# Expert weight loads of a mixture-of-experts step: the fourth load into the work area, ten places for 48 loads, one fill matmul fewer in two waits

## What was changed

Load 3 (the fourth) goes to a new place, `front`, the first 4096 columns of the work area. They hold the input of the output projection until `wout_used` is 8 and the activations of the expert pairs later. Load 3 is issued last of the first eleven loads, after a wait for `wout_used` 8; VectorE's gating of the first pair now also waits until load 3 has been used. The other loads up to 47 go round the ten places, so load 11 waits for load 0 to be used, 12 for 1, 13 for 2, 14 for 4, and so on. The step to eight places, and with it the load of the norm's scale, moves from load 24 to load 48. The third and fourth pair are written out beside the first two, and the loop over pairs starts after them. Two runs of fill matmuls lose one each (12 to 11, 5 to 4). Two semaphores, `wr_scaled` and `cast_ready`, become one, `tables_ready`.

```diff
@@ -117,9 +117,12 @@
 
 
 WIDE = 10
-EXTRA = (2, 3)
-WIDE_SLOT = {0: 4, 1: 5, 4: 6, 5: 7, 6: 0, 7: 1, 8: 2, 9: 3}
-ORDER = (6, 7, 0, 1, 2, 3, 4, 5)
+WIDE_ROUNDS = 2
+WIDE_LOADS = 2 * PAIR_LOADS * WIDE_ROUNDS
+FRONT = 3
+EXTRA = (5, 6)
+WIDE_SLOT = {0: 4, 1: 5, 2: 6, 3: 7, 4: 0, 7: 1, 8: 2, 9: 3}
+ORDER = (1, 2, 3, 4, 5, 6, 7, 0)
 
 
 def trunk_slot(n):
@@ -127,23 +130,29 @@
     return (n + HALF - 1) % HALF
 
 
+def wide_turn(n):
+
+    return n - (n > FRONT)
+
+
 def ring_place(n):
 
     slot = ORDER[n % RING]
-    return slot, n // RING + (slot in (WIDE_SLOT[0], WIDE_SLOT[1]))
+    uses = sum(1 for m in range(WIDE_LOADS - 1) if WIDE_SLOT.get(m % WIDE) == slot)
+    return slot, n // RING + 1 + uses - 3 * WIDE_ROUNDS
...
@@ -275,6 +284,7 @@
         extra1, o = at(MOE, [1, SLOT])
         extra0, o = at(o, [1, SLOT])
         extra = (extra0[:, 0, :], extra1[:, 0, :])
+        front = area[:, 0:SLOT]
         extra_full = (s.extra_full0, s.extra_full1)
         norm_b, norm_t, junk = extra0[:, 0, 0:D], extra0[:, 0, D:D + NB], extra1[:, 0, :]
         parts = h_tok[:, :, :].rearrange("p a d -> p (a d)").bitcast(BF16).rearrange("p (t i d) -> p t i d", t=2, i=3)
@@ -391,23 +401,29 @@
             eng.wait_ge(s.bias_step, 5)
             eng.wait_ge(s.rnn_gated, 4)
             eng.wait_ge(s.staged, 2)
-            for n in range(2 * PAIR_LOADS):
-                pos = n % WIDE
-                if pos in EXTRA:
+            start = [n for n in range(WIDE + 1) if n != FRONT] + [FRONT]
+            for n in start + list(range(WIDE + 1, WIDE_LOADS)):
+                pos = wide_turn(n) % WIDE
+                if n == FRONT:
+                    dst, full = front, s.front_full
+
+                    eng.wait_ge(s.wout_used, KB)
+                elif pos in EXTRA:
                     dst, full = extra[EXTRA.index(pos)], extra_full[EXTRA.index(pos)]
                 else:
                     dst, full = ring[:, WIDE_SLOT[pos], :], ring_full[WIDE_SLOT[pos]]
-                if n >= WIDE:
-
-                    eng.wait_ge(s.ring_used, n - WIDE + 1)
-                elif pos not in EXTRA and WIDE_SLOT[pos] < RING // 2:
+                if n > WIDE:
+                    before = n - WIDE - 1 if n - WIDE - 1 < FRONT else n - WIDE
+
+                    eng.wait_ge(s.ring_used, before + 1)
+                elif n != FRONT and pos not in EXTRA and WIDE_SLOT[pos] < RING // 2:
 
                     eng.wait_ge(s.wout_used, 2 * WIDE_SLOT[pos] + 2)
-                expert_dma(n // PAIR_LOADS, n, dst, full)
+                expert_dma(n // PAIR_LOADS, n % (2 * PAIR_LOADS), dst, full)
             for n in range(2 * PAIR_LOADS):
                 slot = ring_place(n)[0]
-                eng.wait_ge(s.ring_used, 2 * PAIR_LOADS + n - (WIDE if n < RING else RING) + 1)
-                expert_dma(2 + n // PAIR_LOADS, n, ring[:, slot, :], ring_full[slot])
+                eng.wait_ge(s.ring_used, WIDE_LOADS + n - (WIDE if n < RING else RING) + 1)
+                expert_dma(2 * WIDE_ROUNDS + n // PAIR_LOADS, n, ring[:, slot, :], ring_full[slot])
                 if n == RING:
 
                     scale = norm_final.rearrange("(o d) -> o d", o=1)
@@ -415,7 +431,7 @@
                     for half in range(2):
                         eng.dma_start(norm_t[64 * half:64 * half + 64, :],
                                       scale[:, NB * half:NB * (half + 1)].to_broadcast([64, NB])).then_inc(s.fnorm_loaded, 16)
-            with eng.Fori(2, PAIRS // 2) as it:
+            with eng.Fori(WIDE_ROUNDS + 1, PAIRS // 2) as it:
                 for n in range(2 * PAIR_LOADS):
                     slot = ring_place(n)[0]
                     eng.wait_ge(s.ring_used, 2 * PAIR_LOADS * it + (n - RING + 1))
...
@@ -1068,8 +1084,8 @@
 
 
             eng.wait_ge(s.x2_ready, 2 * KB)
-            keep_warm(12, bank[0])
-            eng.wait_ge(s.cast_ready, 3)
+            keep_warm(11, bank[0])
+            eng.wait_ge(s.tables_ready, 3)
             eng.wait_ge(s.bias_step, 5)
             eng.wait_ge(s.split_copy, 6 * (KB - 1) + 2)
             biases(0, 4, 0)
@@ -1148,13 +1164,19 @@
             def full(u, i, it):
 
                 n = PAIR_LOADS * u + i
-                if isinstance(it, int) and it == 0:
-                    pos, turn = n % WIDE, n // WIDE
+                if isinstance(it, int) and it < WIDE_ROUNDS:
+                    n += 2 * PAIR_LOADS * it
+                    if n == FRONT:
+                        eng.wait_ge(s.front_full, 16)
+                        return front
+                    turn, pos = divmod(wide_turn(n), WIDE)
                     if pos in EXTRA:
                         eng.wait_ge(extra_full[EXTRA.index(pos)], 16 * (turn + 1))
                         return extra[EXTRA.index(pos)]
-                    eng.wait_ge(ring_full[WIDE_SLOT[pos]], 16 * (turn + 1))
-                    return ring[:, WIDE_SLOT[pos], :]
+                    slot = WIDE_SLOT[pos]
+                    past = sum(1 for m in range(wide_turn(n)) if m % WIDE == pos)
+                    eng.wait_ge(ring_full[slot], 16 * (past + 1))
+                    return ring[:, slot, :]
                 slot, turn = ring_place(n)
                 eng.wait_ge(ring_full[slot], 48 * it + 16 * turn)
                 return ring[:, slot, :]
@@ -1164,7 +1186,7 @@
 
                 if first:
 
-                    keep_warm(5, bank[7])
+                    keep_warm(4, bank[7])
                     slot_rows(q, 5)
                     gather(q, (0, 1), 6).then_inc(s.first_gather, 1)
                     gather(q, (2, 3), 7).then_inc(s.gather_done, 1)
@@ -1229,8 +1251,9 @@
                         gather_half(q + 1, i - 1)
 
             pair(0, 0, 0, 0, True, first=True)
-            pair(1, 1, 0, 1, True)
-            with eng.Fori(1, PAIRS // 2 - 1) as it:
+            for q in range(1, 2 * WIDE_ROUNDS):
+                pair(q, q % 2, q // 2, q, True)
+            with eng.Fori(WIDE_ROUNDS, PAIRS // 2 - 1) as it:
                 for u in range(2):
                     pair(2 * it + u, u, it, 2 * it + u, True)
             pair(PAIRS - 2, 0, PAIRS // 2 - 1, PAIRS - 2, True)
...
@@ -1669,6 +1692,7 @@
             eng.memset(gw_t[:, NT:2 * P + 64], 0.0)
             weight_hots(0, 0, 0, False)
             one_hots(1, 1, 1, first, False)
+            eng.wait_ge(s.ring_used, FRONT + 1)
             gating(0)
             xe_scale(1, 1)
             one_hots(2, 0, 2, first, True)
```

More of the change, by code:

```diff
@@ L119 @@
 WIDE = 10
-EXTRA = (2, 3)
-WIDE_SLOT = {0: 4, 1: 5, 4: 6, 5: 7, 6: 0, 7: 1, 8: 2, 9: 3}
-ORDER = (6, 7, 0, 1, 2, 3, 4, 5)
+WIDE_ROUNDS = 2
[4 more added lines that the diff above has]
+ORDER = (1, 2, 3, 4, 5, 6, 7, 0)
 def trunk_slot(n):
     return (n + HALF - 1) % HALF
+def wide_turn(n):
+    return n - (n > FRONT)
 def ring_place(n):
     slot = ORDER[n % RING]
-    return slot, n // RING + (slot in (WIDE_SLOT[0], WIDE_SLOT[1]))
+    uses = sum(1 for m in range(WIDE_LOADS - 1) if WIDE_SLOT.get(m % WIDE) == slot)
+    return slot, n // RING + 1 + uses - 3 * WIDE_ROUNDS
 SEMS = """
 head_loaded0 head_loaded1 xr_loaded x_loaded consts_loaded tables_loaded rows_loaded state_loaded wgate_loaded keys_loaded bias_loaded
-extra_full0 extra_full1 fnorm_loaded router_loaded cache_loaded newkv_loaded zeroed consts_set squares sumsq rp_step half_full1 half_full2 half_full3 rrow_done rrow_ready xe_ready
-wr_scaled first_gather first_ready root rstd_ready xn_a xn_v sq_done sq_add sum_done y_scaled inv_ready h_ready kv_evac gates_sig proj_done
+extra_full0 extra_full1 front_full fnorm_loaded router_loaded cache_loaded newkv_loaded zeroed consts_set squares sumsq rp_step half_full1 half_full2 half_full3 rrow_done rrow_ready xe_ready
+first_gather first_ready root rstd_ready xn_a xn_v sq_done sq_add sum_done y_scaled inv_ready h_ready kv_evac gates_sig proj_done
 proj_evac xr_ready kv_tr kvtok_ready kd_tr kd_ready conv_step conv_ready sp_exp
@@ L145 @@
 x_biased x_negmax x_sink_exp x_exp x_scaled attn_gated wout_used final_added x2_ready
-split_copy split_sub h2_tr logits_done negtop top_exp selb_ready rank_done flag_ready cast_ready gather_oh weight_oh
+split_copy split_sub h2_tr logits_done negtop top_exp selb_ready rank_done flag_ready tables_ready gather_oh weight_oh
 gather_done xt_ready up_done glu_ready lin_ready sig_ready gated_ready y_ready ytr_done yt_ready gwt_tr
@@ L1047, in logits @@
                 if m == 0:
-                    eng.wait_ge(s.wr_scaled, 1)
+                    eng.wait_ge(s.tables_ready, 4)
                     eng.wait_ge(s.pv_evac, KB)
@@ L1365, in _ @@
             eng.wait_ge(s.tables_loaded, 32)
-            eng.tensor_copy(tri[:, :], msk(C_TRI, P + TRIO)).then_inc(s.cast_ready, 1)
-            eng.tensor_copy(pick[:, :], masks[0:3 * E_N, C_SEL - C_KEEP:C_SEL - C_KEEP + E_N]).then_inc(s.cast_ready, 1)
-            eng.wait_ge(s.cast_ready, 2)
+            eng.tensor_copy(tri[:, :], msk(C_TRI, P + TRIO)).then_inc(s.tables_ready, 1)
```

(6 more changed lines are left out.)

## The computation

```python
def merge_branches(y_rnn, y_attn, g_rnn, g_attn, w_out):
    m = jnp.concatenate([jax.nn.sigmoid(g_rnn) * y_rnn, jax.nn.sigmoid(g_attn) * y_attn], axis=-1)
    return m @ w_out

def moe(h, w_router, b_router, w_up, b_up, w_down, b_down):
    logits = (t @ w_router + b_router).astype(jnp.float32)
    top_v, top_i = lax.top_k(logits, TOP_K)          # TOP_K = 4 of 32 experts
    wts = jax.nn.softmax(top_v, axis=-1)
    ...
    def run(args):
        xb, e = args
        z = xb @ w_up[e] + b_up[e]                   # 1024 x 2048
        x_glu = jnp.minimum(z[:, ::2], SWIGLU_LIMIT)
        x_lin = jnp.clip(z[:, 1::2], -SWIGLU_LIMIT, SWIGLU_LIMIT)
        y = x_glu * jax.nn.sigmoid(SWIGLU_ALPHA * x_glu) * (x_lin + 1.0)
        return y @ w_down[e] + b_down[e]             # 1024 x 1024
```

## The kernel as it stood

| | before |
|---|---|
| time, median of 3 | 1160.83 us (1160.62 to 1162.13) |
| profiled execution | 1160.91 us, span 1159.1 us |
| TensorE matmuls busy | 1117.6 us (96%) |
| VectorE, ScalarE busy | 306.4 us, 229.8 us |
| granted TensorE clock, mean | 0.999 |
| DMA | 438.64 MB, mean 378 GB/s |
| expert matmuls, up (L1188) | 1984 records, mean 598 ns, idle before them 19.4 us, ended by DMA of in_w_up |
| expert matmuls, down (L1223) | 992 records, mean 598 ns, idle before them 10.4 us, ended by DMA of in_w_down |
| chain that ended last | PE 56%, DMA 37% |

### Its profile

One profiled execution on the slowest core, in us unless ns is written; L12 is line 12 of the kernel. 1 busy time (PEld: TensorE's weight loads), 2 busy tenths in 40 slices (PEclk: granted clock), 3 DMA queues, 4 the chain that ended last, 5 costly groups with the idle time before them and its releaser, 6 DMA issues.

```text
span 1159.1 us, 15004 instructions
## 1 busy us (share of the span) xinstructions
PE 1117.6 (96%) x5789; PEld 496.5 (43%) x5789; DVE 306.4 (26%) x767; ACT 229.8 (20%) x642; POOL 34.0 (3%) x69
## 2 busy tenths in 40 slices
PE   9999999999999999999999999999999999999996
PEld 6687788844343333333333332333232323232322
DVE  6665552031122121312121212121212121212023
ACT  4563453421020101011111111111010101010103
POOL 0200012210000000000000000000000000000000
PEclk9999999999999999999999999999999999999999
DMA  9743537879999999999999999999999999999995
GB/s 350 277 156 111 158 111 309 349 293 428 425 427 403 427 422 430 429 427 424 430 429 428 425 430 427 429 424 430 427 430 425 428 429 429 425 427 429 427 424 230
DMA packets 42113, 438.64 MB, mean 378 GB/s; under 512 B 6881, under 2 KB 9201, under 8 KB 11233
## 3 DMA queue, kind: packets, MB, share of 16 engines
q1 hardware_dynamic: 41448, 436.43, 90.7%
q10 hardware_dynamic: 624, 1.68, 0.4%
HBM read 436.79 MB, written 2.41 MB: 379 GB/s over the span
## 4 chain that ended last, share of the span: by engine, by line
PE 56%; DMA 37%; DVE 2%; SPq 2%; ACT 2%; issue 1%; DVEq 0%; ACTq 0%
DMA ring<-in_w_up 21%; PE bank L1188 18%; DMA ring<-in_w_down 15%; PE bank L1223 12%; PE bank L981 8%; PE bank L1026 5%; PE bank L1131 2%; PE bank L1110 2%; PE bank L1060 1%; SPq L384 1%; PE bank L1144 1%; SPq L386 1%; PE bank L962 1%; PE bank L849 1%; PE bank L1107 0%
## 5 line engine op out<-in xcount | busy, mean ns | idle before, releaser
L1188 PE MATMUL bank<-ring,area 128*64 128x512 f32 x1984 | 451.2, 598 | 19.4 <-DMA ring<-in_w_up 19.4
L1188 PEld LDWEIGHTS bank<-ring,area 128*64 128x64 f32 x1984 | 132.8, 136 | 311.0 <-issue 241.5
L1223 PE MATMUL bank<-ring,area 128*64 128x512 f32 x992 | 227.4, 598 | 10.4 <-DMA ring<-in_w_down 10.4
L720 ACT ACTIVATE area<-area 128x256 f32<-128x256 f32 x64 | 26.7, 418 | 519.8 <-DVE area L1610 519.8
L1598 DVE TENSOR_TENSOR x_tok<-x_tok,bank 128x512 f32<-128x512 f32 x60 | 41.3, 688 | 328.9 <-PE bank L1131 328.9
L1223 PEld LDWEIGHTS bank<-ring,area 128*64 128x64 f32 x992 | 67.7, 136 | 130.2 <-issue 113.6
L981 PE MATMUL bank<-ring 128*128 128x264 f32 (+1 forms) x512 | 121.7, 393 | 0.0
L981 PEld LDWEIGHTS bank<-ring 128*128 128x128 f32 x512 | 95.2, 190 | 21.4 <-issue 4.1
L1635 DVE TENSOR_TENSOR area<-area 128x1024 f32<-128x1024 f32 x15 | 18.4, 1226 | 231.4 <-ACT area L730 231.4
L1131 PE MATMUL bank<-area 128*128 128x512 f32 x128 | 71.7, 643 | 0.8 <-ACT area L712 0.8
L1026 PE MATMUL bank<-area,ring 128*128 128x264 f32 x256 | 59.0, 389 | 0.0
(11 more groups left out here) (258 smaller groups left out, 656.0 us busy)
## 6 DMA issues: line engine op xcount, KB each, us to landing
ring<-in_w_up SPq DMA_DIRECT2D x124, 2048.0 KB, 34.4
ring<-in_w_down SPq DMA_DIRECT2D x40, 2048.0 KB, 34.4
ring<-in_w_down SPq DMA_DIRECT2D x44, 1024.0 KB, 33.0
ring<-in_w_in SPq DMA_DIRECT2D x16, 1024.0 KB, 8.9
ring<-in_w_out SPq DMA_DIRECT2D x8, 1024.0 KB, 4.9
area<-in_w_up SPq DMA_DIRECT2D x4, 2048.0 KB, 15.0
area<-in_w_down SPq DMA_DIRECT2D x4, 1024.0 KB, 17.0
area<-in_x_cols SPq DMA_DIRECT2D x1, 1056.0 KB, 9.9
```

Source lines behind the costliest of these rows:

```text
L720: act(sig[:, n % 2, :], glu[:, n % 2, :], ACT.Sigmoid, scale=ALPHA).then_inc(s.sig_ready, 1)
L1188: m = mm(bank[2 * h + n][64 * e:64 * e + 64, :], xe[:, k, 64 * e:64 * e + 64], w[:, kk, e, NB * n:NB * (n + 1)], start=False, stop=(k == K ...
L1223: m = mm(bank[4 + c][64 * e:64 * e + 64, :], y_t[:, 4 * half + f, 64 * e:64 * e + 64], w[:, f, e, :], start=False, stop=(half == 1 and f = ...
```

## Expected

The prediction took the stream of expert weights to set the end, so only a shorter pause of it helps: -4.9 + 0.9 - 0.3 = -4.3 us, giving 1156.5 us, range 1155.0 to 1158.6.

## On the chip

Run time stayed within half a per cent, down by 0.16%.

| | before | changed |
|---|---|---|
| median, us (16 runs each) | 1161.54 (1160.62 to 1162.68) | 1159.45 (1158.72 to 1161.00) |
| ratio | 1 | 0.9984, 95% interval 0.9978 to 0.9991 |
| profiled execution | 1160.91, span 1159.1 | 1159.22, span 1157.4 |
| expert matmuls, idle ended by DMA | 19.4 and 10.4 us | 18.6 and 9.2 us |

The change gives about 2 us, half of the 4.3 us that were forecast. It lies outside the range, on the slow side. The forecast of 1156.5 us was counted from the first median of the kernel before, 1160.83 us; with 16 runs that median is 1161.54 us, so 0.7 us of the distance to 1159.45 us is the starting point, and 2.2 us are the gain.

The account below looks back on a forecast made before the run.

Parts of the forecast that it names:

- the code of the third and fourth pair: TensorE's expert pairs: writing them out was claimed to cost nothing on this path.
- What bounds the kernel: Expert matmuls, 900 to 1100 us: the weight stream at 428 GB/s sets the end; TensorE, busy 189.14 of 200 us, waits.
- The fourth load in the idle area: Routing pause, about 237.4 to 244.9 us: an eleventh place lets one more load run there, -4.9 us.
- the missed place: After three refills, about 259.6 us: the fourth load's place is not refilled, so the next load waits, +0.9 us.
- The fills: Routing: two fill matmuls fewer bring the first use forward by at most 0.46 us, counted as 0.3 us.
- The later step to eight places: Load 48: TensorE has gained enough by then for eight places to do, so no pause is expected.
- The rival with the clock: Routing: fewer fills lower the granted clock, first expert matmuls take twice as long, about 1165 us; slower was given 0.03.

## Looking back

### Why the prediction was wrong

The measured outcome is a gain of 2.1 us (1161.54 to 1159.45 us, ratio 0.9984, 0.9978 to 0.9991) where 4.3 us were forecast. The gain comes from the fourth load, which now runs in what was a pause of the weight stream: the stream stood 4.1 us earlier after it. The main cause of the shortfall is the code of the third and fourth pair, which the change writes out for TensorE. With those pairs written out alone, and nothing else changed, the old kernel took 1162.77 us against 1161.46 us: 1.3 us slower, ratio 1.0012 (1.0003 to 1.0021), which is 0.3 to 2.4 us. The forecast missed by 2.2 us: 0.2 us of that lie in the size of the first gain, and the rest is within that interval.

**What bounds the kernel.** The prediction said that the stream of expert weights sets the end, since TensorE is busy only 189 of 200 us late in the kernel. That was right, with one refinement that matters: TensorE waits for the last of the 16 parts in which a load lands, not for the stream's mean rate. A load of the changed kernel had its mean landing at 1126.08 us and its last at 1129.09 us, and the matmuls that need it began at 1129.22 us.

**The fourth load in the idle area.** Forecast was a gain of 4.9 us, less 0.9 us for a place that is missed at the fifteenth load, and 0.3 us more from the two fill matmuls fewer: 4.3 us together. Counted from the same point of the trunk, the stream stood 4.1 us earlier once all this was over (79.12 and 79.23 us in two profiles of the changed kernel, 83.31 and 83.25 us in two of the old one). So this part of the sum was right within 0.2 us. Its terms: the missed place showed as 307 GB/s for 2 us at 260 us, and the load concerned landed 5.69 us after the one before it (5.91 us in the second profile) in place of 4.90 us, so 0.8 to 1.0 us. The fills brought 0.09 us and not 0.3: in the changed kernel the next matmul after the eleven fills starts at 236.57 us, just behind a VectorE result of the router that is done at 236.52 us.

It does not show as a wait of TensorE for its own code: with the two pairs written out alone, what grew was its idle time ended by weight loads, from 29.8 us (30.0 us in a second profile) to 31.0 us.

The loss has two parts. The stream as a whole gave back 0.7 us on its way to the last pair: it led by 4.1 us after the routing and by 3.4 us then. Between the same two points the old kernel with only the two pairs written out lost 0.7 us too. And the last part of the last load lay 3.1 us behind the mean of the 16 (2.80 and 3.41 us in two profiles) where it lay 1.9 us behind in the old kernel (1.70 and 2.07 us): 1.2 us more. 4.1 - 0.7 - 1.2 = 2.2 us, and 2.1 us was measured.

The first part is shown: in each profile the mean landing beside one of the transfers comes 0.1 us late. That the five transfers made the second part is shown only in part. In the two profiles of the changed kernel the lag grew by 1.3 and 1.0 us between 455 and 980 us, where they lie, and in none of four profiles without them did it grow there. But with the two pairs written out alone it did not grow there either (1.88 and 1.87 us), and reached 2.89 us only after 1100 us, at transfers such as every kernel has. Which transfer meets the engine that is last looks like chance, and more transfers are more chances: nine further ones, from four more written-out pairs, went with a lag of 4.13 us and a time of 1161.11 us, 1.7 us above the changed kernel.

That a load is done only with all its parts is also how the page "DMA: Bandwidth & Descriptors" of the Trainium skill has it, in "Why a DMA increments its semaphore by 16 and not by 1": only the full 16 means that all data landed. The traces agree: the matmuls start 0.14 us after the sixteenth landing.

**The later step to eight places.** The prediction expected no pause at the step to eight places at load 48, and the records show none up to the load of the norm's scale at about 474 us. It did not ask what the later step earns. With the step first felt at load 32 and only two pairs written out, the stream was 1.2 us further back by 352 us and 0.7 us once the norm's scale was loaded, and that kernel took 1158.56 us (0.9974, 0.9963 to 0.9985) beside 1159.19 us for the changed one (0.9979, 0.9970 to 0.9988). So the later step avoids 0.7 us of pause, and its code costs about 1.3 us. The difference, 0.6 us, is that of the two medians, though their intervals overlap. On balance this half of the change is worth nothing that these runs can show, and the gain is the fourth load's.

**The rival with the clock.** The prediction named one way to a slower kernel, that fewer fills would lower the granted clock in the routing and bring about 1165 us. It did not come: the granted clock is 1.00 from 236 to 246 us, with one fill fewer in each wait.

**What stays open.** Which of the 16 engines an instruction transfer falls on is not in the records, and with it chance enters: kernels with 13 such transfers ended with lags of 1.70, 1.90, 2.07 and 2.46 us. Of the 0.7 us that the stream gave back, five transfers at 0.1 us each are 0.5 us. That is more than their packets alone (five times 1.05 us over 16 engines is 0.3 us), and neither that surplus nor the remaining 0.2 us was explained. The five profiles with the fourth load's place start 202.57 to 203.24 us in, the three without it 202.12 to 202.78 us, so a start that the change delays by a few tenths is not ruled out.

### What to carry to other kernels

In a kernel that keeps all DMA engines full, count the instruction transfers of a change as DMA work: compare the lines of the instruction queues of the page before and after, and charge each transfer to one engine and not to the average: here 0.1 us on the mean of the 16, and about 1.5 us where it hit the one that was last. Where a loop is written out to allow another order of buffers, price the order and the code separately. And before a difference of a microsecond is explained from two profiles, compare both at a point that the change can't reach; here the two starts differed by 0.9 us, and a second profile of the old kernel alone by 0.7 us.

### What the runs showed of the hardware that was not expected

- An engine that falls behind in a saturated stream stays behind: a lag that jumped from 2.18 to 3.65 us at 492 us was still 3.3 us at 980 us. A full pause of the stream does level the engines: round the one at 228 to 232 us in the changed kernel the lag was 1.5 us for the last load before it and 0.5 us for the first after it.
- 0.79 MB for the norm's scale, in packets of 4096 and 2048 bytes, held the stream up by 3.6 us in the kernel before (the mean landings of the loads at 354.68 and 368.09 us, two loads apart, lie 13.4 us apart in place of 9.8 us). That is twice what the same bytes take at 428 GB/s (1.8 us).
